# Gathered rows that hold U and V of an expert together, in a decoder layer's expert stage

### Which function is being tuned?

```python
def peer_ffn(h, wq, subkeys, u, vtab):
    ...                                  # scores, top 16 of each head: eidx, gates
    def block(args):
        xb, eb, gb = args                # 128 tokens
        a = jax.nn.gelu(jnp.einsum('td,thkd->thk', xb, u[eb]), approximate=False)
        return jnp.einsum('thk,thkd->td', gb * a, vtab[eb])
    ...
x = x + g2[:, None] * peer_ffn(h2, ...)
```

### What was edited?

From the third head of blocks 1 to 3 (head 2) on, the rows come from a table `peer_uv` that holds U and V of an expert side by side in 8 KB, laid out before the launch. One indirect DMA for each pick gathers both into one of 12 slots of 8 KB. The slot is free again when TensorE has read the V half. The work on a head is cut into units of two picks (the last two picks of all are units of their own): products, GELU, weights and diagonals are formed for a unit, a unit's weights after the products of the next. `route` is cut into four parts that stand between the units. Each block has its own two PSUM banks, started by the first matmul of the block in place of one with zeros, and a block is closed (`finish`) after the eighth pick of the next. The last four picks, which VectorE added itself, now go through TensorE as all others. The loops over heads are written out. Heads 0 and 1 are gathered as before.

```diff
+    PAIRS = 12
+    SINGLE = 2
...
+    LAST = NG * PH
+    UNITS = [(head, (2 * p, 2 * p + 1)) for head in range(2, LAST) for p in range(PK // 2)]
+    UNITS[-SINGLE // 2:] = [(LAST - 1, (k,)) for k in range(PK - SINGLE, PK)]
...
+        def pair(m):
+            slot = m % PAIRS
+            if slot < 2:
+                return FQ[:, 2 * D * slot:2 * D * (slot + 1)]
+            if slot == 2:
+                return XR[:, 2 * D:4 * D]
+            if slot == 3:
+                return MODS[:, 0:2 * D]
+            at = (2 * (slot - 4) + RING // 2) % RING * D
+            return WR[:, at:at + 2 * D]
+
+        def sums_of(b):
+            return PS[:, 2 * b:2 * b + 2, :]
...
-                for src, used, n in ((peer_u, v_used, 1 - PK), (peer_v, u_used, 1)):
-                    for k in range(PK):
-
-                        pool.wait_ge(used, PK * head + k + n)
-                        gather(src, k, now, k, row_in)
...
-            with pool.Fori(1, NG * PH // 2) as i:
-                for u in range(2):
-                    gather_head(2 * i + u, u)
+            for head in range(2, LAST):
+                now = take_numbers(head)
+                for k in range(PK):
+                    m = (head - 2) * PK + k
+                    if m == 3:
+                        pool.wait_ge(first_out, 16)
+                    elif 4 <= m < PAIRS:
+                        pool.wait_ge(v_used, PK + 2 * (m - 4) + 2)
+                    elif m >= PAIRS:
+                        pool.wait_ge(v_used, 2 * PK + m - PAIRS + 1)
+                    gather(peer_uv, now[:, k:k + 1], pair(m), pair_in[m % PAIRS])
...
+            for n, (head, ks) in enumerate(UNITS):
+                act.wait_ge(u_used, PK * head + ks[-1] + 1)
+                nc.scalar.activation(aw[:, PK + ks[0]:PK + ks[-1] + 1], aw[:, ks[0]:ks[-1] + 1], ACT.Gelu)\
+                 .then_inc(gelu_ready, 1)
+                if n:
+                    diagonals(n - 1)
+                if ks[-1] == 11 and head + AHEAD < LAST:
+                    gates_exp(head + PH + 1 + AHEAD)
+            diagonals(len(UNITS) - 1)
...
-            for b in range(NG):
-                if b:
-                    pe.wait_ge(sums_read, 2 * b)
...
+            def add_row(head, k, v):
+
+                pe.wait_ge(diag_ready, head * PK + k + 1)
                 for h in range(2):
-                    nc.tensor.matmul(sums[:, h, :], zeros[:, 0:P], zeros[:, :], start=True, stop=False)
...
+                    last = nc.tensor.matmul(sums_of(head // PH)[:, h, :], diag[:, k, :], v[:, 512 * h:512 * h + 512],
+                                            start=head % PH == 0 and k == 0, stop=head % PH == PH - 1 and k == PK - 1)
...
+            for head, ks in UNITS:
+                for k in ks:
+                    add_row(head, k, pair((head - 2) * PK + k)[:, D:2 * D])
...
+            def dot(head, k, u, products=aw[:, 0:PK]):
+
+                V.tensor_tensor_reduce(u, u, h2[:, head // PH, :], 1.0, 0.0,
+                                       ALU.mult, ALU.add, products[:, k:k + 1]).then_inc(u_used, 1)
...
+            for n, (head, ks) in enumerate(UNITS):
+                for k in ks:
+                    m = (head - 2) * PK + k
+                    dve.wait_ge(pair_in[m % PAIRS], 16 * (m // PAIRS + 1))
+                    dot(head, k, pair(m)[:, 0:D])
+                if n:
+                    weights(2 + n - 1, *UNITS[n - 1])
+                if head % PH == 0 and ks[-1] == 7:
+                    finish(head // PH - 1)
+                if head + AHEAD < LAST and ks[-1] % 4 == 3:
+                    route_part(head + AHEAD, ks[-1] // 4)
+            weights(2 + len(UNITS) - 1, *UNITS[-1])
+            finish(NG - 1)
...
+    arrays["peer_uv"] = _np.concatenate([arrays["peer_u"], arrays["peer_v"]], axis=2)
```

More of the change, by code:

```diff
@@ L7, in hybrid_hgrn2_dsa_peer_kernel @@
     nc, x, c, w_ada, b_ada, norm1_g, norm2_g, w_in, hg_lb, hg_onorm_g, q_norm_g, k_norm_g,
-    w_a, w_b, w_out, peer_wq, peer_subkeys, peer_u, peer_v, w_packed, w_ik, out,
+    w_a, w_b, w_out, peer_wq, peer_subkeys, peer_u, peer_v, w_packed, w_ik, peer_uv, out,
 ):
@@ L40, in hybrid_hgrn2_dsa_peer_kernel @@
     ROUTE_STEPS = 32
-    SHARED = 4
+    PAIRS = 12
+    SINGLE = 2
     AHEAD = 2
@@ L306, in hybrid_hgrn2_dsa_peer_kernel @@
         qyT = v3(T1, 2, TG)
-        zeros = T2[:, 1024:1536]
         diag = v3(SM, PK, P)
@@ L328, in hybrid_hgrn2_dsa_peer_kernel @@
         unread0 = [XR[:, 3072:4096], FQ[:, 3072:4096]]
-        unread = [h2_0, XR[:, 3072:4096]]
+        closing = HT[:, 3072:4096]
         next_products = aw[:, 3 * PK:4 * PK]
@@ L401, in hybrid_hgrn2_dsa_peer_kernel @@
         early_in = [sem(f"early_in{s}") for s in range(EARLY)]
+        pair_in = [sem(f"pair_in{s}") for s in range(PAIRS)]
         u_used = sem("u_used")
@@ L404, in hybrid_hgrn2_dsa_peer_kernel @@
         diag_ready = sem("diag_ready")
-        summed, sums_read = sem("summed"), sem("sums_read")
-        slot_free = sem("slot_free")
+        half_summed, sums_read = sem("half_summed"), sem("sums_read")
+        first_out = sem("first_out")
         gelu_ready = sem("gelu_ready")
@@ L565, in _ @@
             sp.wait_ge(y0_ready, 2)
-            sp.dma_start(out[0, 0:P, :], x2_0).then_inc(out_done, 16)
+            sp.dma_start(out[0, 0:P, :], x2_0).then_inc(first_out, 16)
             for b in range(NG):
@@ L571, in _ @@
                     sp.dma_start(out[0, (b + 1) * P:(b + 2) * P, cols], x2[:, b, cols]).then_inc(out_done, 16)
-            sp.wait_ge(out_done, 16 * (1 + 2 * NG))
+            sp.wait_ge(first_out, 16)
+            sp.wait_ge(out_done, 16 * 2 * NG)
         @block.gpsimd
@@ L643, in _, with take_numbers, gather @@
                     gather_v0((q - V_LAG) // 4, (q - V_LAG) % 4)
[L645 to L655, removed]
+            def take_numbers(head):
+                now = idx_now[:, head % 2 * PK:(head % 2 + 1) * PK]
+                pool.wait_ge(route_step, (head + 1) * ROUTE_STEPS)
+                pool.tensor_copy(now, ei[:, head * PK:(head + 1) * PK]).then_inc(idx_set, 1)
                 pool.wait_ge(idx_set, head + 1)
                 return now
[L659 to L666, removed]
-                for src, used, n in ((peer_u, v_used, 1 - PK), (peer_v, u_used, 1)):
-                    for k in range(PK):
-                        pool.wait_ge(used, PK * head + k + n)
-                        gather(src, k, now, k, row_in)
-            numbers = [take_numbers(0, 0)]
+            def gather(table, index, at, arrived):
+                pool.indirect_dma_start(at, None, table[0],
+                                        bass.IndirectOffsetOnAxis(ap=index, axis=0)).then_inc(arrived, 16)
+            numbers = [take_numbers(0)]
             for n in range(2 * PK):
                 if n == PK:
-                    numbers.append(take_numbers(1, 1))
+                    numbers.append(take_numbers(1))
                 if n >= EARLY:
@@ L683, in _ @@
                     pool.wait_ge(v0_used, PK * head + k + 1)
-                gather(peer_u, n % PK, numbers[n // PK], n % EARLY, early_in)
+                gather(peer_u, numbers[n // PK][:, n % PK:n % PK + 1], row(n % EARLY), early_in[n % EARLY])
             for n in range(2 * PK):
@@ L693, in _ @@
                     pool.wait_ge(v_used, n - PK + 1)
-                gather(peer_v, n % PK, numbers[n // PK], n % PK, row_in)
-            with pool.Fori(1, NG * PH // 2) as i:
-                for u in range(2):
-                    gather_head(2 * i + u, u)
+                gather(peer_v, numbers[n // PK][:, n % PK:n % PK + 1], row(n % PK), row_in[n % PK])
+            for head in range(2, LAST):
[9 more added lines that the diff above has]
+                    gather(peer_uv, now[:, k:k + 1], pair(m), pair_in[m % PAIRS])
         @block.scalar
@@ L983, in _, with diagonal, diagonals @@
                     hook(QUERY_HOOK[j])
-            def weigh(i, more, products=aw[:, 0:PK]):
-                act.wait_ge(u_used, i * PK + PK)
+            def diagonal(head, k):
+                nc.scalar.activation(diag[:, k, :], ident[:, :], ACT.Copy,
+                                     scale=aw[:, 2 * PK + k:2 * PK + k + 1]).then_inc(diag_ready, 1)
+            for head, products in ((0, aw[:, 0:PK]), (1, next_products)):
+                act.wait_ge(u_used, PK * (head + 1))
                 nc.scalar.activation(aw[:, PK:2 * PK], products, ACT.Gelu).then_inc(gelu_ready, 1)
-                act.wait_ge(weights_set, i + 1)
+                act.wait_ge(weights_set, head + 1)
                 for k in range(PK):
-                    if products is next_products:
+                    if head:
                         act.wait_ge(v_used, k + 1)
[L994 to L1004, removed]
+                    diagonal(head, k)
+                gates_exp(head + PH + 1 + AHEAD)
+            def diagonals(n):
+                head, ks = UNITS[n]
+                act.wait_ge(weights_set, 2 + n + 1)
```

(162 more changed lines are left out.)

1 line of the change is left out of this document (removed).

### What did one profiled run look like?

The page is one execution under the profiler, slowest core; times in us unless marked ns, Lnnn a source line. Parts: engine busy times, 40 slices in busy tenths (PEclk is TensorE's granted clock), DMA queues, the critical chain, the costliest instruction groups (busy, mean ns, idle before and its releaser), DMA issues.

```text
span 2008.2 us, 19334 instructions
## 1 busy us (share of the span) xinstructions
PE 1496.8 (75%) x4720; PEld 755.4 (38%) x4720; DVE 1284.4 (64%) x2964; ACT 397.2 (20%) x891; POOL 1100.2 (55%) x1074
## 2 busy tenths in 40 slices
PE   5999799964757589889687777655677775667776
PEld 2544646632333256545233332222233332223332
DVE  5645411787869848544856667586676658677645
ACT  2123421112112220211221111111221111122110
POOL 0000000634544536555767777787777777777775
PEclk9999899986869689889788888878888887888888
DMA  9851244867767759897999999999999999999997
GB/s 360 303 188 45 108 162 167 334 224 271 276 238 281 258 236 395 330 333 295 399 332 386 390 382 383 396 319 373 374 385 396 387 410 337 376 386 384 393 390 304
DMA packets 172576, 636.97 MB, mean 317 GB/s; under 512 B 21089, under 2 KB 21217, under 8 KB 167905
## 3 DMA queue, kind: packets, MB, share of 16 engines
q0 software_dynamic: 147456, 536.94, 70.4%
q1 hardware_dynamic: 25058, 99.29, 13.0%
HBM read 634.06 MB, written 2.10 MB: 317 GB/s over the span
## 4 chain that ended last, share of the span: by engine, by line
PE 52%; DVE 14%; issue 12%; DMA 11%; POOL 7%; ACT 2%; SPq 1%; POOLq 0%; DVEq 0%; ACTq 0%
PE PS L1315 26%; PE PS L1022 20%; DMA WR<-in_peer_u,idx_now 7%; POOL WR L661 5%; DVE MODS L1804 2%; PE PS L1143 2%; DMA WR<-in_peer_v,idx_now 2%; DVE XR L1804 2%; DMA WR<-in_peer_u,AI 1%; PE PS L1028 1%; POOL WR L631 1%; DVE VG L1713 1%; POOL WR L617 1%; DVE selw L1712 1%; DMA XR<-in_x 1%
## 5 line engine op out<-in xcount | busy, mean ns | idle before, releaser
L1315 PE MATMUL PS<-WR,SM 128*128 128x512 f32 x1520 | 710.0, 631 | 298.4 <-ACT SM L994 298.4
L1315 PEld LDWEIGHTS PS<-WR,SM 128*128 128x128 f32 x1520 | 306.8, 204 | 702.7 <-issue 389.2
L661 POOL DMA_INDIRECT WR<-in_peer_u,idx_now x384 | 408.2, 1063 | 149.1 <-issue 93.1
L661 POOL DMA_INDIRECT WR<-in_peer_v,idx_now x384 | 393.4, 1024 | 126.3 <-issue 109.3
L1804 DVE CUSTOM_DVE_ANT_0 MODS<-WR,HT 128x1024 f32<-128x1024 f32 x192 | 235.6, 1227 | 171.4 <-DMA WR<-in_peer_u,idx_now 165.3
L617 POOL DMA_INDIRECT WR<-in_peer_u,AI x128 | 145.1, 1134 | 204.1 <-DVE onorm L1592 121.2
L1804 DVE CUSTOM_DVE_ANT_0 XR<-WR,HT 128x1024 f32<-128x1024 f32 x192 | 235.3, 1225 | 26.2 <-DMA WR<-in_peer_u,idx_now 22.4
L631 POOL DMA_INDIRECT WR<-in_peer_v,idx_now x128 | 136.8, 1069 | 181.2 <-PE PS L1143 143.9
L1022 PE MATMUL PS<-HT,WR 128*128 128x384 f32 (+1 forms) x448 | 162.1, 520 | 0.6 <-DMA WR<-in_w_packed 0.6
L987 ACT ACTIVATE aw<-aw 128x16 f32<-128x16 f32 x24 | 5.2, 216 | 722.8 <-DVE aw L1804 722.8
L1022 PE MATMUL PS<-WR,HT 128*128 128x512 f32 (+1 forms) x320 | 127.3, 557 | 0.0
(11 more groups left out here) (302 smaller groups left out, 1650.6 us busy)
## 6 DMA issues: line engine op xcount, KB each, us to landing
WR<-in_w_packed SPq DMA_DIRECT2D x30, 1024.0 KB, 7.8
WR<-in_w_in SPq DMA_DIRECT2D x4, 4096.0 KB, 14.2
XR<-in_w_ada SPq DMA_DIRECT2D x16, 1024.0 KB, 5.2
WR<-in_w_ada SPq DMA_DIRECT2D x4, 2048.0 KB, 13.5
WR<-in_peer_v,idx_now POOLq DMA_INDIRECT x512, 6.5
WR<-in_peer_u,idx_now POOLq DMA_INDIRECT x384, 6.0
WR<-in_w_out SPq DMA_DIRECT2D x1, 4096.0 KB, 13.0
WR<-in_w_in SPq DMA_DIRECT2D x1, 3072.0 KB, 13.6
```

The source lines that it names most:

```text
L661: pool.indirect_dma_start(row(slot), None, src[0], bass.IndirectOffsetOnAxis(ap=now[:, k:k + 1], axis=0)).then_inc(arrived[slot], 16)
L1315: last = nc.tensor.matmul(sums[:, h, :], diag[:, k, :], row(k)[:, 512 * h:512 * h + 512], start=False, stop=ends and k == ks - 1)
```

### What were the times without the change?

| | |
|---|---|
| time, median of 3 | 1999.47 us (1997.49 to 2003.21) |
| the profiled execution's own time | 2009.95 us |
| its span | 2008.2 us |
| PE (TensorE matmul) busy | 1496.8 us (75%) |
| DVE (VectorE) busy | 1284.4 us (64%) |
| ACT (ScalarE) busy | 397.2 us (20%) |
| POOL (GpSimd) busy | 1100.2 us (55%) |
| granted TensorE clock, mean | 0.862 of full speed |
| queue of the indirect transfers | 147456 packets, 536.94 MB, 70.4% of 16 engines' span |
| chain of waits that ended last | PE 52%, DVE 14%, issue 12%, DMA 11%, POOL 7% |

### What did the forecast say?

From the third head on, transfers of gathered rows bound the kernel: 369 MB in 911 us at 405 GB/s, 63 us less, minus 3 us for smaller pieces, so 1999.5 - 60 = 1940 us, range 1920 to 1970 us.

### What happened to the run time?

The kernel now needs 4.0% less time.

| | before | after |
|---|---|---|
| time, median | 1999.36 us (4 runs, 1997.49 to 2003.21) | 1920.97 us (4 runs, 1915.30 to 1922.83) |
| ratio, 95% interval | | 0.9601 (0.9576 to 0.9625) |
| the profiled execution's own time | 2009.95 us | 1920.70 us |
| its span | 2008.2 us | 1919.0 us |
| 1100 to 1900 us: GB/s | 379 | 418 |

What follows compares the result with a forecast made beforehand.

Steps and rivals of the forecast that it cites:

- the bytes stay the same, so this is the whole gain: Gathered rows of heads 2 to 23: 369 MB at 405 GB/s take 911 us, 63 us less than 974 us.
- Issues beside products: GpSimd while VectorE multiplies rows: one issue takes 1.99 us after a 0.30 us gap, so 229 GB/s; 1 MB issues give 457.
- The end of a block: VectorE waits 16.5 us for the shared sums, in a slice at 348 GB/s; own banks take the wait away.
- VectorE and ScalarE have room for the small operations of the units: Seven more weight operations a head on VectorE and as many short ones on ScalarE fit into their idle time.
- 3 us lost to smaller pieces at the start and the end: Start and end of the gathered-row stage: smaller pieces take 3 us off the 63 us gain.
- TensorE's clock as the way to a slower kernel: Short bursts hold TensorE's clock low: 352 picks take 1211 us, kernel ends near 2236 us; held unlikely, slower overall 0.09.

### Why was the prediction right in direction and too small in size?

**The main cause.** In the kernel before, GpSimd had no time left. It issued one gather of 128 rows of 4 KB after another; an issue took 0.94 us plus a gap of 0.30 us, and up to 1.99 us while VectorE formed a product, so from 1100 to 1900 us it was busy or between two issues for 757 of 800 us. Its 577 issues there took a mean of 1.04 us, which is about 60 us more in all than at 0.94 us. The transfers got 379 GB/s. The new rows of 8 KB halve the issues for the same bytes; an issue is no shorter (mean 1.15 us in the largest group), but GpSimd has time left for it, and the rate went to 418 GB/s. The runs show it from both sides. With all of the change, but two gathers of 4 KB a pick in place of one of 8 KB, the kernel took 2021.07 us, by the ratio 0.8% more than before. With the kernel before, own banks and a late close for each block, and the second operand of VectorE's products moved from SBUF to PSUM, issues fell to a mean of 0.94 us and the time to 1945.12 us, with 4 KB rows throughout.

| step, in this order | ratio to before | us less |
|---|---|---|
| own banks, late close | 0.9901 | 20 |
| second operand of the products in PSUM, so short issues; still 4 KB rows | 0.9727 | 35 |
| one gather of 8 KB for each pick, units, 12 slots | 0.9601 | 25 |

The microseconds are differences of the ratios on 1999.5 us. By the intervals of the ratios each step is good to about 9 us either way. The second step is no part of the change; it shows what long issues cost, which the change avoids by having half as many. In another order the steps would share the 80 us otherwise.

**The step that failed: "the bytes stay the same, so this is the whole gain", at 405 GB/s.** The prediction took the best stretches of the trace before, 409 to 413 GB/s, as what the transfers can do, and went a little under it. But those were 4 KB rows. With issues out of the way, 4 KB rows stay at 409 GB/s, and 8 KB rows go at 421 to 422 in most windows. With 4 KB rows and short issues the kernel took 1944 to 1945 us, which is the predicted 1940 us within 5 us; the 8 KB rows gave 22 to 25 us more, and the prediction had no term for them. The kernel took 1919.7 us by the ratio, just under a range that began at 1920 us, and 1920.97 us by the median: 20 us less than predicted.

That 4 KB rows come out so near 1940 us is partly luck. The form of the sum holds: the 369 MB at the measured 418 GB/s take 883 us, 91 us less than the 974 us that the prediction read for them from the profiled execution of before; with the 3 us for the pieces at start and end that is 88 us, and the two profiled spans differ by 89 us. But that execution was 10 us slower than the median from which the gain was then subtracted, and 405 GB/s in place of the 409 that 4 KB rows reach costs 9 us the other way. The two slips cancel, and the missing term for the rows is what is left.

The rates give the size of the missing term. A transfer of 512 KB at 409 GB/s takes 1.282 us and one of 1 MB at 421.5 GB/s 2.488 us, so two small ones cost 0.076 us more than a large one, and 352 picks 27 us. As an estimate from these two rates, what is left without that cost is 2.412 us for 1 MB, 435 GB/s. The Trainium skill, "DMA: Bandwidth & Descriptors", section "Where 436 GB/s comes from", puts the limit of SBUF's DMA ports at 435.2 GB/s. The traces agree in that no window of 10 us of the kernel after is above 428. The same section of the Trainium skill puts the limit for transfers out of HBM lower, at about 358 GB/s for each core; these gathers read from HBM and went at 418 to 422, with one core at work, so there the measurement decides. Whether the 0.076 us goes with the length of the rows or with each transfer's completion, no run here tells.

**Issues beside products: right, and now shown.** The prediction read an issue of 1.99 us beside VectorE's products from the timeline and said that issuing, at 229 GB/s in such a stretch, held the transfers back. Where the transfer rate and the issue rate are this close (one issue in 1.24 us is 423 GB/s at best), GpSimd can hardly catch up what it loses beside products. The Trainium skill, "GPSIMD Engine Reference", section "Specifications", says that GpSimd's SBUF interfaces are shared with VectorE, with contention for VectorE instructions that have two SBUF inputs. The traces agree: with two SBUF operands an issue took up to 1.99 us, with one in SBUF and one in PSUM a mean of 0.94 us, beside products of the same 1.22 us. With that operand moved, and two copies a block added for it, two gathers of 4 KB a pick took 1944.21 us in place of 2021.07 us.

**The end of a block: right.** VectorE's wait of 16.5 us for the shared sums was named as the second cause. Own banks for each block and a late close, alone in the kernel before, gave 20 us (13 to 26), and the window at the block's end went from 348 to 382 GB/s.

**VectorE and ScalarE have room for the small operations of the units: right.** VectorE was busy 75 to 77 us in 100 and waited almost only for rows.

**3 us lost to smaller pieces at the start and the end: right for the end.** From the start of VectorE's work on the last row to the end of the span it was 9.0 us before (1999.19 to 2008.2) and is 11.9 us after (1907.08 to 1919.0). The start lost nothing. From 1000 to 1100 us, where the stage begins, the rate went from 359 to 420 GB/s; as an estimate that is 6.1 MB, or 15 us at 418 GB/s, of the 89 us between the two profiled spans. How much of it is the larger slots is open: with short issues and 4 KB rows the old 16 slots had 376 GB/s there and the 12 new ones 408, and the two kernels still took the same time.

**TensorE's clock as the way to a slower kernel: it went the other way.** The fear was that short bursts with pauses would hold the clock at its lower level. Before, bursts of 64 passes, about 30 us each, with pauses of 13.8 us on average had a mean granted clock of 0.84 in the stage; after, bursts of mostly 8 passes, 3.7 us, with pauses of 1.6 us on average had 0.96, near the upper level of 2.4 GHz. The prediction gave this way little weight, which was right, but it took long bursts for the safe case. The gain does not come from the clock: of the two kernels with 4 KB rows and short issues, one had 0.87 and the other 0.96 from 1100 to 1900 us, and they took 1945 and 1944 us.

### What carries over to other kernels?

Before a transfer-bound stage is believed, add up the issuing engine: busy time plus gaps close to the span, and few waits for other engines, mean that the issue rate sets the transfer rate, even where the DMA engines show 99% busy. The best stretch of a trace shows the ceiling for its own rows and transfers only; a change of their size needs a term of its own. And an operand that is read again and again by VectorE beside GpSimd's gathers can stand in a free PSUM bank: here that alone took 35 us from a kernel, for two copies a block. In the kernel after it was not tried; GpSimd has time to spare there.

### What did the runs show of the hardware that was not expected?

- The DMA share was 1.00 or 1.01 in windows of 100 us of before at 385 to 391 GB/s, and 1.03 at 409 GB/s in the kernels with short issues. A share near 1 did not mean that the transfers could go no faster.
- The cost of an issue does not grow with the row: the shortest was 0.93 us for 128 rows of 4 KB and of 8 KB alike.
- Memsets on GpSimd were not lengthened by products that lengthened its issues. In the kernel after with two memsets of 128 x 512 floats behind each gather, from 1100 to 1900 us, the memsets took 0.534 us on average and none took more than 0.67 us, while its issues still took a mean of 1.155 us in the largest group.
- Two gathers a pick in the new order were slower than before (ratio 1.0077) although that kernel had the banks that were worth 20 us: issues of U rows took a mean of 1.17 us in the largest group, against 1.05 us before. Why they are longer there, with products that come in pairs and not 16 in a row, the runs leave open.
